# Expert rows of a decoder block turned by the DMA that loads them

### Which function is being tuned?

```python
h_pad = jnp.concatenate([h, jnp.zeros((1, D), h.dtype)], axis=0)[row_token]
h_pad = h_pad.reshape(n_blocks, MOE_BLOCK, D)          # blocks of 128 rows, D = 1024

def expert_block(args):
    xb, e = args
    return jnp.dot(jax.nn.silu(jnp.dot(xb, w1[e])) * jnp.dot(xb, w3[e]), w2[e])   # w1, w3: 1024 x 512; w2: 512 x 1024

y_pad = lax.map(expert_block, (h_pad, block_e)).reshape(P, D)
```

### What was edited?

The load of the expert rows becomes a transposing DMA from device memory straight into the tile that the matmuls read; the turns on PE, their PSUM tile and the copy on DVE are gone, and six turned tiles stand where six plain and three turned ones stood. The DMA puts feature c * 128 + p into partition p of slice c, so the rows are written to `h2all` in another order of features: POOL's add reads both inputs with a step of eight elements.

```diff
-                                pool.tensor_tensor(out=h2all[:, t, :], in0=x1t[t % 2][:], in1=B2b[:], op=ALU.add).then_inc(
+                                pool.tensor_tensor(out=h2all[:, t, :].rearrange("q (c p) -> q c p", c=8),
+                                                   in0=x1t[t % 2][:].rearrange("q (p c) -> q c p", c=8),
+                                                   in1=B2b[:].rearrange("q (p c) -> q c p", c=8), op=ALU.add).then_inc(
                                     h2_done.sem, h2_done.up())
...
-                pXT = M.ps(ph, [128, 8, 128], BF16, "pXT")
...
-                xb = [M.sb(ph, [128, D], BF16, "xb") for _ in range(6)]
-                xT3 = [M.sb(ph, [128, 8, 128], BF16, "xT") for _ in range(3)]
+                xT = [M.sb(ph, [128, 8, 128], BF16, "xT") for _ in range(6)]
...
                             if k >= 6:
-                                sp.wait_ge(xt_full.sem, xt_full.at(k - 5))
+                                sp.wait_ge(u_full.sem, u_full.at(k - 5))
                             b = rows(k)
-                            sp.dma_start(out=xb[k % 6][:], in_=xpad_d[b * 128:(b + 1) * 128, :]).then_inc(
+                            sp.dma_start_transpose(out=xT[k % 6][:], in_=xpad_d[b * 128:(b + 1) * 128, :]).then_inc(
                                 x_ld[k % 6].sem, x_ld[k % 6].up())
...
-                        def turn_x(k):
-                            pe.wait_ge(x_ld[k % 6].sem, x_ld[k % 6].at(k // 6 + 1))
-                            if k >= 1:
-                                pe.wait_ge(xt_done.sem, xt_done.at(k))
-                            for c in range(8):
-                                ins = pe.transpose(pXT[:, c, :], xb[k % 6][:, c:D:8], ident[:])
-                            ins.then_inc(xt_full.sem, xt_full.up())
...
-                            pe.wait_ge(xt_done.sem, xt_done.at(k + 1))
+                            pe.wait_ge(x_ld[k % 6].sem, x_ld[k % 6].at(k // 6 + 1))
...
                             for c in range(8):
-                                ins = pe.matmul(pG[k % 2][:], lhsT=xT3[k % 3][:, c, :], rhs=W1[l][:, c * D_EXP:(c + 1) * D_EXP],
+                                ins = pe.matmul(pG[k % 2][:], lhsT=xT[k % 6][:, c, :], rhs=W1[l][:, c * D_EXP:(c + 1) * D_EXP],
                                                 start=(c == 0), stop=(c == 7))
...
                         for k in range(NBLK):
-                            if k + 2 < NBLK:
-                                turn_x(k + 2)
                             if k + 1 < NBLK:
                                 gate(k + 1)
...
-                        def rows_out(k):
-                            v.wait_ge(xt_full.sem, xt_full.at(k + 1))
-                            if k >= 3:
-                                v.wait_ge(u_full.sem, u_full.at(k - 2))
-                            v.tensor_copy(xT3[k % 3][:], pXT[:]).then_inc(xt_done.sem, xt_done.up())
```

More of the change, by code:

```diff
@@ L1691, in stage_experts @@
                 y_st = K.ring("y_st", 3)
-                xt_full, xt_done, g_full, u_full, silu_done, act_done, at_full, at_done, y0_full, y1_full, y0_done, y1_done = (
-                    K.sig(n) for n in ["xt_full", "xt_done", "g_full", "u_full", "silu_done", "act_done", "at_full", "at_done",
+                g_full, u_full, silu_done, act_done, at_full, at_done, y0_full, y1_full, y0_done, y1_done = (
+                    K.sig(n) for n in ["g_full", "u_full", "silu_done", "act_done", "at_full", "at_done",
                                        "y0_full", "y1_full", "y0_done", "y1_done"])
@@ L1761, in up @@
                             for c in range(8):
-                                ins = pe.matmul(pU[k % 2][:], lhsT=xT3[k % 3][:, c, :], rhs=W3[l][:, c * D_EXP:(c + 1) * D_EXP],
+                                ins = pe.matmul(pU[k % 2][:], lhsT=xT[k % 6][:, c, :], rhs=W3[l][:, c * D_EXP:(c + 1) * D_EXP],
                                                 start=(c == 0), stop=(c == 7))
@@ L1785, in down @@
                                 ins.then_inc(full.sem, full.up())
-                        turn_x(0)
-                        turn_x(1)
                         gate(0)
@@ L1843, in gated @@
                                 act_done.sem, act_done.up())
-                        rows_out(0)
-                        rows_out(1)
                         gated(0)
                         for k in range(NBLK):
-                            if k + 2 < NBLK:
-                                rows_out(k + 2)
                             if k + 1 < NBLK:
```

### What does the profiler show before the change?

How to read it: one execution, slowest core, us unless ns; L and a number is a source line. 1 busy time by engine, 2 the same in 40 slices (tenths; PEclk the granted TensorE clock), 3 DMA queues, 4 the chain that set the end, 5 groups by cost and what they waited for, 6 DMA issues and landing times. The chain is left out here.

```text
span 3962.8 us, 52166 instructions; the slowest of 8 cores (3847.1 to 3962.8 us)
## 1 busy us (share of the span) xinstructions
PE 2672.4 (67%) x14792; PEld 1447.4 (37%) x14792; DVE 1927.2 (49%) x3791; ACT 1424.3 (36%) x2958; POOL 962.8 (24%) x993
## 2 busy tenths in 40 slices
PE   2467878378777868878619898756740689999500
PEld 0333434144444444545304343334420344445200
DVE  3156767377667667777501111156660222333366
ACT  0034444167747747757501111122310122222211
POOL 0111111100110111011102212212216344445487
PEclk7588989699989988999859999878865799999755
DMA  7698787758988988968797989644415998866698
GB/s 111 96 150 133 138 139 118 120 117 152 159 128 154 166 128 146 170 132 160 131 218 136 203 155 199 118 127 133 138 49 194 319 353 297 305 226 216 220 309 261
DMA packets 607737, 685.83 MB, mean 173 GB/s; under 512 B 453346, under 2 KB 503650, under 8 KB 583906
## 3 DMA queue, kind: packets, MB, share of 16 engines
q0 software_dynamic: 114192, 327.29, 38.9%
q1 hardware_dynamic: 465764, 238.28, 29.5%
q10 hardware_dynamic: 27504, 116.93, 9.0%
HBM read 753.01 MB, written 259.56 MB: 256 GB/s over the span
## 5 line engine op out<-in xcount | busy, mean ns | idle before, releaser
L1088 ACT ACTIVATE P<-pS 128x1024 bf16<-128x1024 f32 (+7 forms) x640 | 557.3, 874 | 288.2 <-PE pS L1023 107.0
L1042 PE MATMUL pO<-dv,AT 128*128 128x256 bf16 x2112 | 358.9, 286 | 102.0 <-DMA AT<-P 101.0
L997 PE MATMUL pA<-hTg,Wd 128*128 128x512 bf16 x1024 | 310.8, 400 | 162.5 <-DVE t L1122 107.6
L1023 PE MATMUL pS<-dkT,dqT 128*128 128x512 bf16 (+3 forms) x1088 | 331.7, 378 | 24.0 <-ACT P L1088 22.9
L1149 DVE SCALAR_TENSOR_TENSOR P<-P,ratio 128x1024 bf16<-128x1024 bf16 (+4 forms) x320 | 334.4, 1095 | 15.0 <-DVE ratio L1144 0.5
L1042 PEld LDWEIGHTS pO<-dv,AT 128*128 128x128 bf16 x2112 | 203.7, 102 | 226.4 <-issue 135.0
L1295 DVE TENSOR_TENSOR m<-pp,sg 128x512 f32<-128x512 f32 x64 | 44.3, 692 | 472.0 <-ACT sg L1282 276.8
L587 PE MATMUL pP<-Wr,hT 128*128 128x512 bf16 x1024 | 238.7, 388 | 0.0
L1842 DVE TENSOR_TENSOR act<-pU,sgt 128x512 bf16<-128x512 f32 x95 | 65.7, 692 | 352.4 <-PE pU L1762 249.6
L1270 PE MATMUL pp<-hg,Wg 128*128 128x512 bf16 x1024 | 231.5, 379 | 0.0
L1270 PE MATMUL pp<-rg,Wro 128*128 128x512 bf16 x512 | 127.5, 394 | 138.2 <-DMA Wg<-w_in 108.4
(11 more groups left out here) (229 smaller groups left out, 5088.7 us busy)
## 6 DMA issues: line engine op xcount, KB each, us to landing
ypad_d<-yblk ACTq DMA_DIRECT2D x95, 512.0 KB
wb_eg<-w_exp_gate POOLq DMA_DIRECT2D x32, 1024.0 KB, 11.4
hTg<-hT_d ACTq DMA_DIRECT2D x32, 1024.0 KB, 6.0
wb_eu<-w_exp_up POOLq DMA_DIRECT2D x32, 1024.0 KB, 10.0
wb_ed<-w_exp_down POOLq DMA_DIRECT2D x32, 1024.0 KB, 13.4
xpad_d<-zt SPq DMA_DIRECT2D x24, 1024.0 KB, 36.8
xb<-xpad_d SPq DMA_DIRECT2D x95, 256.0 KB
xt<-x ACTq DMA_DIRECT2D x32, 512.0 KB, 6.2
```

Of the source, the lines that this page charges most:

```text
L997: ins = pe.matmul(p[:], lhsT=W[:, k, s * 128:(s + 1) * 128], rhs=hTg[n % 2][:, k, :], start=(k == 0), stop=(k == 7))
L1023: ins = pe.matmul(p[:, b0 * 128:(b0 + nb) * 128], lhsT=q, rhs=dkT[:, c, k0:k0 + nb * 128], start=True, stop=True)
L1042: ins = pe.matmul(pO[j % 2][:, 0:256], lhsT=AT[j % 3][:, kb, :], rhs=dv[:, (g % KR) * 4 + kb % 4, :], start=(kb == 0), stop=(kb == nkb(j) ...
L1088: act.activation(out=P[j % 3][:, c, ch * 1024:ch * 1024 + w], in_=pS[N % 2][:, 0:w], func=AF.Exp, scale=sc_scale, accum_out=lsum[j % 3][:, ...
```

### What were the times without the change?

| | |
|---|---|
| time, median of 3 runs | 4001.49 us (3919.77 to 4065.42) |
| profiled execution: its time, its span | 3964.36 us, 3962.8 us |
| spans of the 8 cores | 3847.1 to 3962.8 us |
| PE, DVE, ACT, POOL busy | 67%, 49%, 36%, 24% |
| DMA share of a core's 16 DMA engines, expert stage by 100 us from 3,100 | 0.96, 1.00, 0.87, 0.73, 0.80 |
| `xpad_d` rows loaded | 95 x 256 KB, first issue at 3062.0 us, last at 3668.2 us |
| the add that writes `h2all` on POOL | 32 x 2.34 us, 2618.3 to 2917.6 us |

### Faster or slower?

Run time went up by 5.9%.

The changed kernel takes 4221.49 us (median of 10 runs), the kernel before 3950.6 us (median of 10). The ratio is 1.059, with a 95% interval of 1.054 to 1.065: clearly slower. The profiled execution has a span of 4141.4 us on its slowest core, 4023.1 to 4141.4 us over the eight.

What follows compares the result with a forecast made beforehand. The prediction took DMA to bound the expert stage's first 40 blocks or so and PE the last 55; -27 us saved on PE, +32 us DMA work and +15 us waits gave +20 us: 4,020 us, within 3,950 to 4,130 us.

Steps and rivals of the forecast that it cites:

- the +20 us of the sum: Whole kernel: net change forecast from -27 us on PE, +32 us of DMA work and +15 us of waits.
- the DMA term: Expert stage: a turned block costs 28 engine-us against about 15 plain, 0.8 us more per block, 32 us over 40 blocks.
- the DMA-bound part: Expert stage, first 40 blocks or so: DMA engines set the pace; the added DMA work lengthens it by 32 us.
- 15 us of waits: Expert stage, PE-paced part: DMA share rises from 0.80 to above 0.9, bringing waits estimated at 15 us.
- the 108 us that the prediction took as free: Expert stage: DMA time of some 108 us taken as free to absorb added DMA work, in the clearly slower case.
- The strongest way to slower: Expert stage: turning from device memory costs 56 engine-us a block, adding 243 us of DMA work; about 4,135 us in all.
- The saving on PE: Expert stage, last 55 blocks: eight turns removed from PE save 0.50 us of 5.90 us each, 27 us.
- POOL's add "taken as unchanged": POOL's add, now reading with a step of eight, was assumed to take as long as before; no rows showed such a step.
- Off the path: Expert stage: the copy on DVE was said not to set the pace, so its removal counted for nothing.

### Why was the prediction wrong?

The prediction was 4,020 us within 3,950 to 4,130 us, likeliest within 2% of the kernel before, whose median stood at 4,001 us then; measured were 4221.49 us against 3950.6 us, and the ratio of 1.059 is far from the +20 us of the sum.

- **The main cause.** DMA transposes that run while the expert weights stream keep their packets open on the 16 DMA engines three times as long as a plain load does, and slow every other transfer. A block's rows cost 47 engine-us turned in the changed kernel, 15 plain before (an engine-us is one of the 16 engines with a packet open for 1 us); weights went from 50 to 57 engine-us per MB and output tiles from 40 to 52. Transposing loads added to the kernel before, into tiles that nobody reads, made it 6.6% slower (ratio 1.057 to 1.076), as much as the change; there the plain rows had moved to ACT's queue too. The DMA turn without POOL's new step made it 5.2% slower (two runs). Plain loads cut into as many packets of 256 bytes cost 0.9% (two runs).
- **The step that failed: the DMA term.** The prediction took 28 engine-us for a turned block from the attention stage, 13 more than plain, and so 32 us for the DMA-bound part and 15 us of waits: 47 us in all, against 27 us saved. The price was carried from a stage that moves 148 GB/s to one that moves 281 GB/s. Measured were 32 more for each block, and 7 more per MB of weights and 12 more per MB of output tiles on top, which the sum did not have at all. The expert stage grew by 148 us (622 to 770), not by 20. Counted in the prediction's own way that is an estimate of 95 x 32 / 16 = 190 us for the rows, 101 MB x 7 / 16 = 44 us for the weights and 50 MB x 12 / 16 = 37 us for the output tiles, less the 108 us that the prediction took as free: 163 us.
- **The price holds only where traffic is light.** With the weights loaded once, a turned block took 24 engine-us, even less than the 28 taken. What grows is the number of long packets: half of the turned ones took 18 ns with and without the weights, but those over 100 ns were 1.3% without the stream and 6.5% with it, where they hold 60% of the time.
- **The strongest way to slower** in the prediction was close in size, 56 engine-us for a block and 135 us on the stage, by luck. Its reason was that the rows are read out of device memory, and that was wrong. The kernel with rows loaded plain and turned from SBUF to SBUF was as slow (ratio 1.071), and the turn itself took 42 engine-us a block.
- **The saving on PE** was sized right. With the weights loaded once PE needed 5.40 us a block, for 5.90 in the kernel before. In the changed kernel it can't be had, since PE waits: 169 us for turned rows on the slowest core between 3,100 and 3,850 us. The granted clock fell with the pauses (0.85 for 0.97 in one stretch).
- **POOL's add "taken as unchanged"** was a second miss. With its inputs read in steps of 32 bytes it took 3.80 us for 2.34 us, and the DVE instruction beside it, which ends 0.55 us after POOL's, grew as much. PE's turns waited 46 us for that one in the stage, 32 before. The routing stage went from 301 to 340 us. This step alone made the kernel 0.55% slower (0.16 to 0.94%). The Trainium skill, page "GPSIMD Engine Reference", section "Performance pitfalls for Q7 kernels", puts an SBUF read whose step in bytes is over 8 at about half more for each element, in kernels written for that engine's cores. The 62% measured here, for a built-in add, agree in kind and are somewhat more.
- **"Off the path"** was right for the copy on DVE in the expert stage, as far as the waits show: between 3,100 and 3,700 us none of PE's was for it. But engines were looked at there alone, not in the stage that pays for the new order.

The runs bear on two pages of the Trainium skill. The Trainium skill, page "Advanced Engine Details and Errata", section "X-Bar Transpose (TRN2)", calls transposing DMAs as fast as regular ones. For the median packet of 256 bytes the trace agrees, with 18 ns turned or plain; for the whole load it disagrees, with 47 against 15 engine-us for the same 256 KB beside the weights, and 24 without them. The Trainium skill, page "DMA: Bandwidth & Descriptors", section "Why small descriptors are slow (HBM only)", puts the overhead of 256-byte descriptors at 27%. The plain load in pieces took 18.9 engine-us for 14.8, 28% more, but that is near only in the means, which hold waiting: by the median packets, eight pieces of 18 ns take 144 ns and the 2 KB packet that they replace takes 84 ns, 71% more.

What stays open is how a turned packet holds the others up. The runs show that the full loss needs turning and the weights' stream together; they don't show whether the weights' being gathered by POOL's indirect DMA matters, or only their amount. Neither was tried alone.

### What carries over to other kernels?

Price a DMA transpose by a run in the stage where it shall work, with that stage's other traffic; a duration from a quieter stage can be far too short (28 engine-us for 47 here), and it leaves out what the neighbours pay. Moving work from PE to the DMA engines pays where PE sets the pace and the engines are idle. Here their share was 0.73 to 1.00 and PE's turn was only 0.50 of 5.90 us. And when a layout is changed for one stage's sake, cost the instruction that now steps through memory in the stage that writes it, together with the engine that waits beside it.

### What did the runs show of the hardware?

- The same transposing loads took 23 ns of an engine for each packet of some 250 bytes without the weight stream and 41 to 55 ns with it (means of the cores, four kernels); plain packets of 256 bytes took 18 ns with it.
- The mean of a turned packet is made by few. In the changed kernel the median was 18 ns, as for plain pieces; one packet in a hundred took over 645 ns, for 168 ns without the weight stream and 24 ns for plain pieces.
- A DMA share can pass 1: in 3,500 to 3,600 us it read 1.09 while 201 GB/s were moved, before it was 0.80 at 258 GB/s. A high share isn't high throughput.
- A TENSOR_SCALAR of DVE on 128 x 1024 float32 took 0.754 us without POOL at work, 2.21 us beside a POOL add of 2.34 us, and 3.67 us beside one of 3.80 us. The Trainium skill, page "SBUF — State Buffer", section "Who interferes with whom", describes a port pair that DVE and POOL share and that, with DVE in a mode that uses both of its ports, one of them holds for a whole instruction. The 0.55 us between the two ends, the same in 31 tiles on every core, agree with it; the mode of this instruction is shown by no run.
